# Expert down product as three single-pass products, two buffers of down weights, lists in two operations

**Profiler page.** How to read it: one execution, slowest core, us unless ns; L and a number is a source line. 1 busy time by engine, 2 the same in 40 slices (tenths; PEclk the granted TensorE clock), 3 DMA queues, 4 the chain that set the end, 5 groups by cost and what they waited for, 6 DMA issues and landing times.

```text
span 1397.2 us, 17029 instructions
## 1 busy us (share of the span) xinstructions
PE 1300.4 (93%) x5805; PEld 990.0 (71%) x5805; DVE 823.5 (59%) x1285; ACT 632.3 (45%) x655; POOL 199.6 (14%) x196
## 2 busy tenths in 40 slices
PE   6999999999999989969999999999999999998971
PEld 5887777778788877847777776776776776675760
DVE  4334353433343556676767777677677677664398
ACT  4311342531334224245566565665565665564221
POOL 2000002000000004232121221211211211221100
PEclk9999999999999999879999999999999999999985
DMA  7221211213233423738999999999999999994961
GB/s 242 91 91 61 90 61 61 62 59 115 96 106 108 156 91 121 289 118 322 357 367 353 357 357 352 350 355 346 346 343 339 354 338 353 359 350 145 374 244 60
DMA packets 82408, 319.17 MB, mean 228 GB/s; under 512 B 16232, under 2 KB 19904, under 8 KB 57408
## 3 DMA queue, kind: packets, MB, share of 16 engines
q1 hardware_dynamic: 57728, 273.69, 53.4%
q0 software_dynamic: 18784, 33.63, 6.5%
q10 hardware_dynamic: 5856, 11.34, 2.3%
HBM read 314.40 MB, written 38.80 MB: 253 GB/s over the span
## 4 chain that ended last, share of the span: by engine, by line
PE 76%; DVE 9%; DMA 8%; ACT 3%; issue 3%; ACTq 1%; SPq 0%; DVEq 0%
PE ps L1592 19%; PE ps L1594 18%; PE ps L1593 18%; PE aux L1888 12%; DMA gu<-in_w_up_e 7%; PE ps L1859 3%; DVE yt L1518 2%; ACT gu_h L971 1%; PE aux L1911 1%; DVE state L1143 1%; PE aux L1672 1%; DVE xgT_l L1427 1%; DVE gu_l L1461 1%; DVE xres L1441 1%; DMA x_in<-in_x 1%
## 5 line engine op out<-in xcount | busy, mean ns | idle before, releaser
L1461 DVE TENSOR_TENSOR gu_l<-gu,gu_h 128x2048 fp32r<-128x2048 f32 x128 | 288.1, 2291 | 166.9 <-ACT gu_h L971 166.9
L971 ACT ACTIVATE gu_h<-gu 128x2048 fp32r<-128x2048 f32 x128 | 238.1, 1912 | 38.5 <-DMA gu<-in_w_up_e 38.3
L1888 PE MATMUL aux<-dn,hidT 128*128 128x512 f32 x512 | 235.4, 602 | 1.2 <-ACT hidT L991 1.2
L1592 PE MATMUL ps<-gu_h,xgT_h 128*128 128x512 f32 x512 | 207.5, 405 | 15.9 <-DVE xgT_l L1427 13.5
L1041 DVE TENSOR_TENSOR w_l<-raw,w_h 128x2048 fp32r<-128x2048 f32 x41 | 94.0, 2291 | 193.4 <-ACT w_h L729 193.4
L1594 PE MATMUL ps<-gu_h,xgT_l 128*128 128x512 f32 x512 | 202.0, 395 | 0.0
L1593 PE MATMUL ps<-gu_l,xgT_h 128*128 128x512 f32 x512 | 201.2, 393 | 0.0
L729 ACT ACTIVATE w_h<-raw 128x2048 fp32r<-128x2048 f32 x48 | 91.8, 1915 | 187.3 <-PE ps L1594 179.9
L1888 PEld LDWEIGHTS aux<-dn,hidT 128*128 128x128 f32 x512 | 92.1, 190 | 93.2 <-issue 91.8
L977 ACT ACTIVATE y_sb<-aux 128x1024 f32<-128x1024 f32 x64 | 65.7, 1026 | 169.4 <-PE aux L1888 169.4
L692 POOL DMA_INDIRECT y_rows<-y_sb,ixs x64 | 65.1, 1018 | 507.0 <-ACT y_sb L977 401.8
(11 more groups left out here) (318 smaller groups left out, 1981.0 us busy)
## 6 DMA issues: line engine op xcount, KB each, us to landing
gu<-in_w_gate_e SPq DMA_DIRECT2D x64, 1024.0 KB, 7.1
gu<-in_w_up_e SPq DMA_DIRECT2D x64, 1024.0 KB, 15.7
dn<-in_w_down_e SPq DMA_DIRECT2D x64, 1024.0 KB, 15.0
raw<-in_w_in SPq DMA_DIRECT2D x28, 1024.0 KB, 5.0
yt<-y_rows SPq DMA_DIRECT2D x3, 4096.0 KB, 15.4
raw<-in_w_pa SPq DMA_DIRECT2D x4, 1024.0 KB, 5.2
raw<-in_w_pb SPq DMA_DIRECT2D x4, 1024.0 KB, 5.1
raw<-in_w_out SPq DMA_DIRECT2D x4, 1024.0 KB, 5.0
```

The costliest lines, as they stand in the source:

```text
L971: nc.scalar.activation(gu_h[s % 2][:, :, at, :], gu[s % 3][:, :, at, :], ACT.Copy).then_inc(gu_high, 1)
L1461: TT(gu_l[s % 3][:, :, at, :], gu[s % 3][:, :, at, :], gu_h[s % 2][:, :, at, :].bitcast(F32), ALU.subtract).then_inc(gu_low, 1)
L1592: mm(bank, a_h, b_h, start=first, stop=False)
L1888: ins = mm(aux[:, 2 + c, :], hidT[:, k, :], dn[s % 3][:, k, c * W:(c + 1) * W], start=(k == 0), stop=(k == 1))
```

**Old kernel.**

| | before |
|---|---|
| median of 3 runs | 1401.07 us (1399.1 to 1406.01) |
| the profiled execution: its time / its span | 1398.99 us / 1397.2 us |
| TensorE busy | 1300.4 us (93%) |
| VectorE busy | 823.5 us (59%) |
| ScalarE busy | 632.3 us (45%) |
| one expert's turn, from one down product's start (900.24 us) to the next (910.47 us) | 10.23 us |
| down product, TensorE, all experts | 235.4 us |
| TensorE busy in 800 to 880 us | 80.00 us of 80, granted clock 1.00 |
| VectorE busy in 800 to 880 us | 57.42 us of 80 |
| DMA share in 800 to 880 us, rate | 0.96, 357 GB/s |
| time in the chain that ended last: `gu` weights landing | 7% of the span |

**Computes.**

```python
combine = zeros((T, N_EXPERTS)).at[arange(T)[:, None], eidx].set(wsel)   # 8 experts of 64 for each token
hg = jnp.einsum('td,edf->tef', xb, w_gate_e)      # D = 1024 -> 256
hu = jnp.einsum('td,edf->tef', xb, w_up_e)
hid = jax.nn.silu(hg) * hu * combine[..., None]
routed = jnp.einsum('tef,efd->td', hid, w_down_e) # 256 -> 1024
x = layer_norm(ALPHA * x + routed + shared + ple, ln2_g, ln2_b)
```

**Patch.** The down weights and the hidden rows are now split as the gate and up weights were: ScalarE writes the rounded parts `dn_h` (one buffer) and `hidT_h`, VectorE the remainders `dn_l` (in place of `dn`, now two buffers) and `hidT_l`, and the down product is three single-pass products. ScalarE and VectorE do this for expert u-1 in the turn of u, between the two halves of the gate and up weights of u+1. ScalarE drains the down product of u-2, no longer u-1, there. The list product gives nine columns in groups of three; one reduction and one addition make the indices and the weight from them, where seven small operations stood. VectorE's wait for the scatter stands at the head of its turn instead of its end. Other hunks (the table's columns, offsets, semaphores) are left out here.

```diff
@@ -230,27 +230,29 @@
...
-        sg = small2("sg", [P, DE])
-        hid = small2("hid", [P, DE])
-        hidT = small2("hidT", [P, 2, P])
-        ixg = [small2(f"ixg{n}", [P, 1], U32) for n in range(6)]
-        ixs = [small2(f"ixs{n}", [P, 1], U32) for n in range(6)]
-        cw = [small2(f"cw{n}", [P, 1]) for n in range(6)]
-        list_parts = small2("list_parts", [P, NLIST])
-        list_token = small2("list_token", [P, 1])
-        list_row = small2("list_row", [P, 1])
-        list_weight = small2("list_weight", [P, 1])
+        sg = sb("sg", [P, DE], F32, at_ws)
+        hidT_h = sb("hidT_h", [P, 2, P], F32R, at_ws + KB)
+        hidT_l = small2("hidT_l", [P, 2, P], F32R)
+        list_index = small2("list_index", [P, 6, 2], U32)
+        list_sum = small2("list_sum", [P, 6, 3])
+        ixg = [list_index[:, n, 0:1] for n in range(6)]
+        ixs = [list_index[:, n, 1:2] for n in range(6)]
+        cw = [list_sum[:, n, 2:3] for n in range(6)]
-        dn = [sb(f"dn{b}", [P, 2, D], F32, at) for b, at in enumerate((0, 8 * KB, spot2[0]))]
+        dn = [sb(f"dn{b}", [P, 2, D], F32, 8 * KB * b) for b in range(2)]
+        dn_l = [sb(f"dn_l{b}", [P, 2, D], F32R, 8 * KB * b) for b in range(2)]
+        dn_h = sb("dn_h", [P, 2, D], F32R, spot2[0])
...
@@ -524,21 +528,21 @@
                 if first:
                     sp.wait_ge(slice_done, S + 12)
                 gu_load(2, 2)
-                dn_load(2, 2)
 
                 def next_gu(e, s):
                     wait_in_loop(gu_done, ps_no * NEXP + e - 2)
                     gu_load(e, s % 3)
 
                 def next_dn(e, s):
-                    wait_in_loop(dn_done, ps_no * NEXP + e - 2)
-                    dn_load(e, s % 3)
+                    wait_in_loop(dn_done, ps_no * NEXP + e - 1)
+                    dn_load(e, s % 2)
 
                 next_gu(3, 3)
                 with sp.Fori(0, (NEXP - 4) // 6) as i:
                     for s in range(4, 10):
                         next_gu(6 * i + s, s)
-                        next_dn(6 * i + s - 1, s - 1)
+                        next_dn(6 * i + s - 2, s - 2)
+                next_dn(NEXP - 2, NEXP - 2)
                 next_dn(NEXP - 1, NEXP - 1)
 
                 wait_in_loop(gu_done, (ps_no + 1) * NEXP - 2)
@@ -961,14 +966,23 @@
             def experts_of_pass(ps_no, first=False):
                 T0, E0, S0 = ps_no * (NEXP + 1), ps_no * NEXP, ps_no * (16 * NEXP // 2)
 
-                def high(e, s, i):
-
-                    act.wait_ge(gu_landed[s % 3], ps_no * (32 * turns(s % 3, 3)) + 32 * (among(s, i, 3) + 1))
-                    if s >= 2:
-                        act.wait_ge(gu_done, E0 + e - 1)
-                    for n in range(2):
-                        at = slice(n * HK, (n + 1) * HK)
-                        nc.scalar.activation(gu_h[s % 2][:, :, at, :], gu[s % 3][:, :, at, :], ACT.Copy).then_inc(gu_high, 1)
+                def high(e, s, i, n):
+
+                    if n == 0:
+                        act.wait_ge(gu_landed[s % 3], ps_no * (32 * turns(s % 3, 3)) + 32 * (among(s, i, 3) + 1))
+                        if s >= 2:
+                            act.wait_ge(gu_done, E0 + e - 1)
+                    at = slice(n * HK, (n + 1) * HK)
+                    nc.scalar.activation(gu_h[s % 2][:, :, at, :], gu[s % 3][:, :, at, :], ACT.Copy).then_inc(gu_high, 1)
+
+                def hidden_high(v, s, i):
+
+                    act.wait_ge(hidt_done, E0 + v + 1)
+                    nc.scalar.activation(hidT_h[:, :, :], aux[:, 0, 0:2 * P].rearrange("p (k s) -> p k s", k=2),
+                                         ACT.Copy).then_inc(hidt_ready, 1)
+                    act.wait_ge(dn_landed[s % 2], ps_no * (16 * turns(s % 2, 2)) + 16 * (among(s, i, 2) + 1))
+                    wait_any(act, dn_done, E0 + v)
+                    nc.scalar.activation(dn_h[:, :, :], dn[s % 2][:, :, :], ACT.Copy).then_inc(dn_high, 1)
 
                 def rows_out(v, s, i):
 
@@ -981,21 +995,25 @@
                     if s == 0 and first:
                         act.wait_ge(wp_added, NT)
                     if s < NEXP - 1:
-                        high(u + 1, s + 1, i)
+                        high(u + 1, s + 1, i, 0)
+                    if s >= 2:
+                        rows_out(u - 2, s - 2, i)
+                    if s:
+                        hidden_high(u - 1, s - 1, i)
+                    if s < NEXP - 1:
+                        high(u + 1, s + 1, i, 1)
                     act.wait_ge(gu_done, E0 + u + 1)
                     nc.scalar.activation(sg[:, :], ps[:, 2, 0:DE], ACT.Silu).then_inc(silu_ready, 1)
                     xgt_hi(T0 + u + 2)
-                    if s:
-                        rows_out(u - 1, s - 1, i)
-                    act.wait_ge(hidt_done, E0 + u + 1)
-                    nc.scalar.activation(hidT[:, :, :], aux[:, 0, 0:2 * P].rearrange("p (k s) -> p k s", k=2),
-                                         ACT.Copy).then_inc(hidt_ready, 1)
 
                 if first:
                     act.wait_ge(slice_done, S + 16)
-                high(0, 0, 0)
+                for n in range(2):
+                    high(0, 0, 0, n)
                 xgt_hi(T0 + 1)
                 experts_in_order(act, expert)
+                rows_out(NEXP - 2, NEXP - 2, 0)
+                hidden_high(NEXP - 1, NEXP - 1, 0)
                 rows_out(NEXP - 1, NEXP - 1, 0)
 
             experts_of_pass(0, first=True)
...
@@ -1404,23 +1423,12 @@
 
             def list_of(q, count):
                 dve.wait_ge(list_done, count)
-                wait_any(dve, rows_listed, count - 1)
-                at = 8 * (q % 2)
-                nc.vector.tensor_copy(list_parts[:, :], aux[:, 1, at:at + NLIST]).then_inc(list_step, 1)
-                part = [list_parts[:, n:n + 1] for n in range(NLIST)]
-                dve.wait_ge(list_step, 4 * count - 3)
-
-                STT(list_token[:, :], part[1], float(P), part[0], ALU.mult, ALU.add).then_inc(list_step, 1)
-                TT(list_weight[:, :], part[3], part[4], ALU.add).then_inc(list_step, 1)
-                dve.wait_ge(list_step, 4 * count - 1)
-                STT(list_row[:, :], list_token[:, :], float(TOPK), part[2], ALU.mult, ALU.add).then_inc(list_step, 1)
-                nc.vector.tensor_scalar(ixg[q][:, :], list_token[:, :], float(P * NOWHERE), None, ALU.add)
-                TT(cw[q][:, :], list_weight[:, :], part[5], ALU.add).then_inc(list_ready, 1)
-
-            def rows_of(q, count):
-                dve.wait_ge(list_step, 4 * count)
-                nc.vector.tensor_scalar(ixs[q][:, :], list_row[:, :], float(P * NOWHERE * TOPK - 1), None,
-                                        ALU.add).then_inc(rows_listed, 1)
+                at = 16 * (q % 2)
+                nc.vector.tensor_reduce(list_sum[:, q, :], aux[:, 1, at:at + NLIST].rearrange("p (s c) -> p s c", s=3),
+                                        AX.X, ALU.add).then_inc(list_summed, 1)
+                dve.wait_ge(list_summed, count)
+                nc.vector.tensor_scalar(list_index[:, q, :], list_sum[:, q, 0:2], float(NOWHERE), None,
+                                        ALU.add).then_inc(list_ready, 1)
 
             def xgt_lo(count):
                 dve.wait_ge(xgt_high, count)
@@ -1450,41 +1458,51 @@
                         dve.wait_ge(scattered[0], ps_no * (16 * NEXP // 2))
                         dve.wait_ge(scattered[1], ps_no * (16 * NEXP // 2))
                     list_of(n, L0 + n + 1)
-                    rows_of(n, L0 + n + 1)
                     if n == 0:
                         onehot_of(0, 2, L0 + 1)
-                def low(e, s):
-
-                    for n in range(2):
-                        dve.wait_ge(gu_high, 2 * (E0 + e) + n + 1)
-                        at = slice(n * HK, (n + 1) * HK)
-                        TT(gu_l[s % 3][:, :, at, :], gu[s % 3][:, :, at, :], gu_h[s % 2][:, :, at, :].bitcast(F32),
-                           ALU.subtract).then_inc(gu_low, 1)
+                def low(e, s, n):
+
+                    dve.wait_ge(gu_high, 2 * (E0 + e) + n + 1)
+                    at = slice(n * HK, (n + 1) * HK)
+                    TT(gu_l[s % 3][:, :, at, :], gu[s % 3][:, :, at, :], gu_h[s % 2][:, :, at, :].bitcast(F32),
+                       ALU.subtract).then_inc(gu_low, 1)
+
+                def hidden_low(v, s):
+
+                    dve.wait_ge(hidt_ready, E0 + v + 1)
+                    TT(hidT_l[:, :, :], aux[:, 0, 0:2 * P].rearrange("p (k s) -> p k s", k=2), hidT_h[:, :, :].bitcast(F32),
+                       ALU.subtract).then_inc(hidt_low, 1)
+                    dve.wait_ge(dn_high, E0 + v + 1)
+                    TT(dn_l[s % 2][:, :, :], dn[s % 2][:, :, :], dn_h[:, :, :].bitcast(F32), ALU.subtract).then_inc(dn_low, 1)
 
                 if not again:
                     gate_read(0)
                     dve.wait_ge(x1_stored, 16 * NT)
                     add_embedding(0)
-                low(0, 0)
```

(64 more changed lines are left out.)

**Outcome.** Change in run time: +6.0%.

The kernel after takes 1485.99 us (median of 4 runs, 1484.24 to 1489.5), the one before 1402.7 us (4 runs): ratio 1.0599, 95% interval 1.0573 to 1.0624, slower by 83 us. The profiled execution of after took 1486.02 us, its span is 1484.4 us against 1397.2 us.

The account below looks back on a forecast made before the run. It took TensorE, without gaps at 10.23 us a turn, as the bound, with weights at a DMA share of 0.96 close behind. 1401 - 25 + 100 + 4 = 1480, less shorter landings: 1474 us, 8 in 10 between 1435 and 1498.

Parts of the forecast that it names:

- The sum itself: Whole kernel: 1401 us, less 25 for ordinary turns, plus 100 for ten waits, plus 4 for the last split: 1480 us.
- shorter landings in a quieter queue: Scatter landings: expected to take some time back from the sum of 1480 us, giving the predicted 1474 us.
- VectorE stands for some 11 us in each of ten turns: Loop's first turn, s = 3: VectorE waits at its head for the scatter of u-2, standing still some 11 us.
- The scatter is down 14 to 15 us after the last gate and up product: Turn s = 3: ScalarE's drain of u-2 done at about 5 us, its scatter landed 8.8 us after issue.
- TensorE loses about 10 us in each: Ten turns with s = 3: VectorE's remainders for the down product come late, costing TensorE 100 us in all.
- The down product saves 0.7 to 0.8 us: TensorE, each turn: eight passes in 3.68 us become twelve single passes at 0.23 us pitch, 2.8 us.
- An ordinary turn falls to 9.8 us, 25 us less in all: Experts' stage: a turn of 10.23 us falls 0.4 us to the weights' 9.8 us, some 25 us over 64 experts.
- The last split adds 4 us behind the experts: After the experts: splitting for the last down product adds 4 us.
- The strongest other way: Ten waits: scatter lands early enough or buffered work hides most, giving 1380 us; chance of faster by over 0.5% 0.09.

**Why the prediction was right.**

**The main cause.** A turn is VectorE's work for one expert u. In ten of the 64 turns, VectorE waits at the head of its turn for the scatter of expert u-2 to land, since the loop's first turn (s = 3) lacks the minus one in its count that the other five have; the buffers need only the scatter of u-4. The ten waits are 107.3 us, and these ten long turns take 20.28 us on average, where a turn before took 10.40: 99 us in all. With the count corrected alone, the kernel took 1390.9 us against 1490.94 us for the same code with the old count: 100 us. With the wait moved to the head in the kernel before, and nothing else changed, it took 1477.94 us against 1401.51.

Point by point:

- *The time*, 1474 us, with a range of 1435 to 1498: measured 1485.99. The sum itself stood at 1480; the 6 us taken off for shorter landings in a quieter queue did not come. The scatter's landing stayed at a median of 8.9 us, 8.8 before.
- *VectorE stands for some 11 us in each of ten turns*: 10.7 us each. *The scatter is down 14 to 15 us after the last gate and up product*: in the turn from 860 to 882 us, 14.2 us after the start of the silu that follows that product (859.85 to 874.07).
- *TensorE loses about 10 us in each*: the long turns are 9.9 us longer than a turn before. Between the starts of TensorE's down products, a long turn is 19.89 us on average and one of the 43 turns away from a wait is 9.69 us, 10.2 us less.
- *Left out of the forecast: the clock.* The granted clock falls while TensorE stands (0.50, the 1.2 GHz level, from 875 to 883 us), and the down product behind the stand takes 4.48 us (880.13 to 884.61) instead of the 2.89 us of the turn before; over the ten it is 4.91 us on average. This falls in the turn behind the long one, which is 11.66 us between the same starts, 2.0 us above the 9.69: some 20 us in all that the sum did not have. The rule on the falling clock in the Trainium skill, "TensorE: Matmul & The Clock Gate", section "What's actually happening", has the idle state at 1.2 GHz; the trace agrees, with 0.50 of 2.4 GHz in those 8 us.
- *The down product saves 0.7 to 0.8 us*, from 3.68 to 2.8 us (which would be 0.9): from its first product to the next work on TensorE it was 3.52 us (910.47 to 913.99), and is 2.89 us (860.63 to 863.52), so 0.6 us.
- *An ordinary turn falls to 9.8 us, 25 us less in all*: the term was mis-sized, and that the sum hardly shows it is luck. It began from a turn of 10.23 us, read in one stretch, where the mean of the kernel before is 10.40, and it let the DMA share rise from 0.96 to 1. By VectorE's turns, the 43 away from a wait took 9.83 us, 24.5 us less than before in all, but the ten right behind a long one took 10.89 us, 4.9 us more in all, which leaves 20. And 9.83 us seems to be the turn of a kernel whose loads catch up in each stand: with the count corrected and no long turn at all it was 10.14 us, only 0.26 less than before. There ScalarE waited 36.7 us in all for up weights and 28.0 us for down weights to land, against 12.4 and 8.3 us in the kernel after; that the stands make this difference is read from these waits and no run tests it by itself. The whole gain of the changed down product and lists is then 11 us (1390.9 against 1401.51), not 21 (25 less 4 for the end). The DMA share of that run's 80 us stretches, 640 to 1200 us, stayed at 0.92 to 0.96, at 353 to 371 GB/s. Whether the rate of the loads sets that turn, or that a down buffer now comes free later relative to its use, no run here separates.
- *The last split adds 4 us behind the experts*: 4.45 us.
- The strongest other way, that the scatter lands early enough or buffered work hides the ten waits, did not happen in any of the four kernels with the long count at the head: 107.3, 110.9, 115.7 and 93.7 us of it were waited out.

**What to carry to other kernels.**

- A wait that is stricter than the buffers need is free only where it stands. Before a change moves one, read in the trace what ends it and when, and set that against its new place: here 1.49 us at the end of a turn became 10.7 us at its head. In a loop body that holds several turns, work out each turn's count by hand and compare what each waits for.
- A faster product of single passes is paid in splitting work elsewhere. Here TensorE saved 0.6 us a turn, and a turn became 0.26 us shorter once the count was right, with the loads at a DMA share above 0.9 and VectorE at about 93% busy.
- An engine's drain can only go earlier in its order if the other engine's product is done by then. With ScalarE's drain put ahead of 1.9 us of rounding, ScalarE stood some 2.4 us for the down product in most turns, the drain ended no earlier, and the kernel took 1535.28 us instead of 1485.99.

**What the runs showed of the hardware.**

**Indirect DMAs take longer to issue behind a VectorE operation with two inputs in SBUF.** GpSimd's groups, 640 to about 1280 us, of the kernel before:

```profile
L679 POOL DMA_INDIRECT xg<-x_rows,ixg x62 | 66.7, 1076 | 20.9 <-issue 20.9
L692 POOL DMA_INDIRECT y_rows<-y_sb,ixs x62 | 63.1, 1018 | 494.7 <-ACT y_sb L977 389.6 <-DVE cw L1418 105.2
```

and of the kernel after, 640 to 1370 us:

```profile
L684 POOL DMA_INDIRECT xg<-x_rows,list_index x62 | 136.6, 2203 | 105.1 <-DVE list_index L1430 80.3 <-issue 24.8
L697 POOL DMA_INDIRECT y_rows<-y_sb,list_index x63 | 93.1, 1477 | 399.2 <-ACT y_sb L991 399.2
```

In the kernel after, a remainder on VectorE runs from 857.29 us for 2.29 us, to the next one's start at 859.51; the gather issued in it at 858.05 takes 2.42 us and ends at 860.47, 0.96 us behind that start. Those at 848.21 (2.71 us, ends 0.97 us after VectorE's next start at 849.95) and 907.81 do the same, while the scatter at 865.62, with VectorE standing, takes 1.01 us. So an issue seems to begin when the running operation ends. Beside an operation with one input in PSUM it does not wait: the scatter at 886.70 us begins inside `hidT_l<-aux,hidT_h` (886.65 us, 0.42 us long) and takes 1.01 us. The rule in the Trainium skill, "SBUF — State Buffer", section "Who interferes with whom", is that a VectorE instruction with two SBUF inputs contends with a GpSimd instruction that reads SBUF; these timelines agree with that, with the 2.42 us against 1.01 us. It cost little here: TensorE waited 3.3 us in all for gathered rows, in 5 waits, though the chain that ended last runs through their landings with 4% of the span. What the longer issues cost by themselves no run here shows.

**The clock falls in a stand of TensorE and stays low for some work behind it.** Windows of 2 us of the kernel after (busy us of PE, PEld, DVE, ACT, POOL, then the granted clock, DMA share, GB/s):

```profile
871.00:873.00 2.00, 0.00 (x0) 0.00 (x0) 0.00 (x0) 1.57 (x2) 0.00 (x0) 1.00 0.85 346
873.00:875.00 2.00, 0.00 (x0) 0.00 (x0) 0.87 (x3) 0.75 (x1) 0.00 (x0) 0.60 1.00 410
...
879.00:881.00 2.00, 0.87 (x2) 0.79 (x3) 2.00 (x2) 0.00 (x0) 0.00 (x0) 0.50 0.43 133
881.00:883.00 2.00, 2.00 (x6) 1.54 (x6) 2.00 (x3) 0.00 (x0) 0.00 (x0) 0.50 0.01 2
883.00:885.00 2.00, 2.00 (x10) 1.67 (x9) 1.97 (x5) 0.11 (x1) 0.00 (x0) 0.84 0.00 0
```

TensorE's last work ahead of the stand ends at about 870.4 us. The granted clock goes to 0.50, and with TensorE busy again from 880.13 us it is at 0.84 on average in 883 to 885 us and at 1.00 in the window from 885. Its products start 0.43 us apart (881.14 to 881.57) at the low level and 0.23 us apart after (883.90 to 884.14). The DMA share falls to nothing in the same stretch, as the loads wait for buffers that only TensorE's products set free: a stand also stops the loads. Over the ten stands the down product behind takes 4.24 to 5.28 us, 4.91 on average, where it takes 2.89 at full clock: 2.0 us each, 20 us in all, in the turns behind the long ones.
